# Split diagonals in the gated delta stage: two single-pass products in place of one full product

### Which function is being tuned?

```python
def _gated_delta_rule(q, k, v, beta, g):        # q, k were l2-normalised over the head
    ...
    g = jnp.cumsum(g, axis=-1)
    decay = jnp.exp(jnp.where(incl, g[..., :, None] - g[..., None, :], -jnp.inf))
    kb = k * beta[..., None]
    a_mat = jnp.where(strict, jnp.einsum('bhnid,bhnjd->bhnij', kb, k) * decay, 0.0)
    sol = lax.linalg.triangular_solve(a_mat + eye, rhs, left_side=True, lower=True, unit_diagonal=True)
    u, w = sol[..., :dv], sol[..., dv:]
    attn = jnp.einsum('bhnid,bhnjd->bhnij', q, k) * decay

    def step(state, inp):
        v_new = u_c - jnp.einsum('bhcd,bhde->bhce', w_c, state)
        o_c = (jnp.einsum('bhcd,bhde->bhce', q_c * jnp.exp(g_c)[..., None], state)
               + jnp.einsum('bhij,bhje->bhie', attn_c, v_new))
        state = (state * jnp.exp(g_last)[..., None]
                 + jnp.einsum('bhcd,bhce->bhde', k_c * jnp.exp(g_last - g_c)[..., None], v_new))
        return state, o_c
```

### What does the change do?

The inverse norms and the cumulated decays are each split into a high part, rounded to float32r, and the rest. GpSimd writes one diagonal of each part, and TensorE adds the two float32r products with a float32r copy of the matrix of ones in the same bank. VectorE makes the parts once, ahead of the stage.

```diff
--- before.py
+++ after.py
@@ -282,6 +282,11 @@
         g_oss = put("g_oss", [P, 4])
         g_oroot = put("g_oroot", [P, 4])
         g_orinv = put("g_orinv", [P, 4])
+        same_r = put("same_r", [P, P], F32R)
+        rinv_h = put("rinv_h", [P, 64], F32R)
+        rinv_l = put("rinv_l", [P, 64], F32R)
+        gcum_h = put("gcum_h", [P, NB, 4], F32R)
+        gcum_l = put("gcum_l", [P, NB, 4], F32R)
         l1_room = place[0] - l1_small
         acc = at("acc", [P, SEQ], 112 * KB)
         tmp = [at("tmpA", [P, SEQ], 116 * KB), at("tmpB", [P, SEQ], 120 * KB)]
@@ -2317,8 +2322,8 @@
         g_P = [gk(f"P{l}", 128 + l, 4, 64) for l in range(5)]
         g_BT = gk("BT", 133, 5, 4, 64)
         g_kbe = [gk(f"kbe{i}", 138 + 2 * i, 4, P) for i in range(2)]
-        g_scale = gk("scale", 142, 8, 64)
-        g_decay = gk("decay", 144, 4, 64)
+        g_scale = [at(f"g_scale{i}", [P, 8, 64], off * KB, F32R) for i, off in enumerate((142, 153))]
+        g_decay = [at(f"g_decay{i}", [P, 4, 64], off * KB, F32R) for i, off in enumerate((144, 155))]
         g_dif = gk("dif", 145, 4, 64)
         g_E = gk("E", 146, 2, 4, 64)
         g_MM = gk("MM", 148, 2, 4, 64)
@@ -2394,13 +2399,16 @@
                     pe.wait_ge(S("pb_moved"), 15)
                 pe.wait_ge(S("g_diag"), b + 1)
                 pe.wait_ge(S("g_aa"), b)
-                pe.matmul(bank(0), same[:, :], flat(g_scale[:, :, :]), start=True, stop=True).then_inc(S("g_m1"), 1)
+                pe.matmul(bank(0), same_r[:, :], flat(g_scale[0][:, :, :]), start=True, stop=False)
+                pe.matmul(bank(0), same_r[:, :], flat(g_scale[1][:, :, :]), start=False, stop=True).then_inc(S("g_m1"), 1)
 
             def spread_decay(b):
                 pe.wait_ge(S("g_atc"), b)
                 if b >= 4:
                     pe.wait_ge(S("g_y"), b - 3)
-                pe.matmul(bank(1)[:, 0:256], same[:, :], flat(g_decay[:, :, :]), start=True, stop=True).then_inc(S("g_gb"), 1)
+                pe.matmul(bank(1)[:, 0:256], same_r[:, :], flat(g_decay[0][:, :, :]), start=True, stop=False)
+                pe.matmul(bank(1)[:, 0:256], same_r[:, :], flat(g_decay[1][:, :, :]), start=False,
+                          stop=True).then_inc(S("g_gb"), 1)
 
             def key_rows(b):
                 pe.wait_ge(S("g_vb"), b + 1)
@@ -2706,7 +2714,7 @@
             def copy(o_, i_):
                 return act.activation(o_, i_, ACT.Copy)
 
-            act.wait_ge(S("g_scal"), 1)
+            act.wait_ge(S("g_scal"), 2)
             for n in range(-2, NB):
                 S_, L_, A_, O_ = 0 <= n, n + 1 in range(NB), n + 2 < NB, n >= 1
                 if L_:
@@ -2773,15 +2781,18 @@
         def gdn_pool(pool):
 
             pool.wait_ge(S("w_used"), n_ab + 24 + RING)
-            pool.wait_ge(S("g_scal"), 1)
+            pool.wait_ge(S("g_scal"), 2)
 
             def prepare(b):
                 pool.wait_ge(S("g_m1"), b)
-                pool.tensor_tensor(g_scale[:, :, :], ident_c[:, :].unsqueeze(1).broadcast_to([P, 8, 64]),
-                                   rinv[:, 8 * b:8 * b + 8].unsqueeze(2).broadcast_to([P, 8, 64]), ALU.mult)
+                for part, r in enumerate((rinv_h, rinv_l)):
+                    pool.tensor_tensor(g_scale[part][:, :, :], ident_c[:, :].unsqueeze(1).broadcast_to([P, 8, 64]),
+                                       r[:, 8 * b:8 * b + 8].bitcast(F32).unsqueeze(2).broadcast_to([P, 8, 64]), ALU.mult)
                 pool.wait_ge(S("g_gb"), b)
-                pool.tensor_tensor(g_decay[:, :, :], ident_c[:, :].unsqueeze(1).broadcast_to([P, 4, 64]),
-                                   per_row(gcum, b, 64), ALU.mult).then_inc(S("g_diag"), 1)
+                for part, r in enumerate((gcum_h, gcum_l)):
+                    last = pool.tensor_tensor(g_decay[part][:, :, :], ident_c[:, :].unsqueeze(1).broadcast_to([P, 4, 64]),
+                                              per_row(r[:, :, :].bitcast(F32), b, 64), ALU.mult)
+                last.then_inc(S("g_diag"), 1)
                 pool.wait_ge(S("g_mm"), b)
                 pool.tensor_tensor(g_MP[:, :, :, :], order_c[:, :, :].unsqueeze(2).broadcast_to([P, 2, 4, 64]),
                                    prow[:, b, :, :].unsqueeze(3).broadcast_to([P, 2, 4, 64]), ALU.mult).then_inc(S("g_mp"), 1)
@@ -3024,7 +3035,13 @@
             dve.tensor_tensor(bk[:, :, :], bk[:, :, :], rk, ALU.mult)
             dve.tensor_tensor(ekd[:, :, :], ekd[:, :, :], rk, ALU.mult)
             dve.tensor_tensor(egc[:, :, :], egc[:, :, :], rq, ALU.mult)
-            dve.tensor_scalar(outg[:, 1:2], outg[:, 0:1], 0.5, None, ALU.mult).then_inc(S("g_scal"), 1)
+            dve.tensor_scalar(outg[:, 1:2], outg[:, 0:1], 0.5, None, ALU.mult)
+            dve.tensor_copy(same_r[:, :], same[:, :])
+            dve.tensor_copy(rinv_h[:, :], rinv[:, :])
+            dve.tensor_copy(gcum_h[:, :, :], gcum[:, :, :]).then_inc(S("g_scal"), 1)
+            dve.wait_ge(S("g_scal"), 1)
+            dve.tensor_tensor(rinv_l[:, :], rinv[:, :], rinv_h[:, :].bitcast(F32), ALU.subtract)
+            dve.tensor_tensor(gcum_l[:, :, :], gcum[:, :, :], gcum_h[:, :, :].bitcast(F32), ALU.subtract).then_inc(S("g_scal"), 1)
 
         kv_wide = at("kv_wide", [P, NB, P], 120 * KB)
         kv_col = at("kv_col", [P, 2, NB], 152 * KB)
```

### Where does the old version spend its time?

The page is one execution under the profiler, slowest core; times in us unless marked ns, Lnnn a source line. Parts: engine busy times, 40 slices in busy tenths (PEclk is TensorE's granted clock), DMA queues, the critical chain, the costliest instruction groups (busy, mean ns, idle before and its releaser), DMA issues.

```text
span 2436.2 us, 33784 instructions
## 1 busy us (share of the span) xinstructions
PE 2372.8 (97%) x12922; PEld 1873.7 (77%) x12922; DVE 1686.1 (69%) x2669; ACT 1020.5 (42%) x1802; POOL 541.1 (22%) x501
## 2 busy tenths in 40 slices
PE   9999999998999999999999999989999999999998
PEld 6587778884568788888888876766878888888887
DVE  5389976865856787777655577627678777765557
ACT  5423224554654443333333444538444333333344
POOL 5025534320100043334340000000004343332000
PEclk9999988998999999999999999999999999999999
DMA  6121110010023355545486641110235455548663
GB/s 183 52 78 44 44 36 2 2 37 1 27 69 96 121 181 173 171 151 169 159 308 230 190 130 44 35 52 27 88 120 195 152 172 172 173 164 310 215 192 130
DMA packets 236271, 298.26 MB, mean 122 GB/s; under 512 B 13424, under 2 KB 175232, under 8 KB 227024
## 3 DMA queue, kind: packets, MB, share of 16 engines
q1 hardware_dynamic: 220848, 207.66, 27.7%
q0 software_dynamic: 15264, 88.45, 9.7%
HBM read 206.95 MB, written 88.60 MB: 121 GB/s over the span
## 4 chain that ended last, share of the span: by engine, by line
PE 88%; DVE 7%; ACT 3%; issue 2%; POOL 0%; DVEq 0%; ACTq 0%; POOLq 0%
PE ps L375 25%; PE ps L377 24%; PE ps L376 24%; PE ps L3092 1%; PE ps L3080 1%; PE ps L3112 1%; DVE met L2210 1%; ACT d_p L1720 1%; PE ps L2447 1%; PE ps L2461 1%; PE ps L2456 1%; PE ps L2500 1%; PE ps L1992 1%; PE ps L2509 1%; PE ps L2424 1%
## 5 line engine op out<-in xcount | busy, mean ns | idle before, releaser
L375 PE MATMUL ps<-uhi,whi 128*128 128x512 f32 x608 | 244.9, 403 | 7.9 <-DVE ulo L534 3.4
L375 PE MATMUL ps<-q_T,whi 128*128 128x512 f32 x640 | 249.2, 389 | 1.6 <-ACT upr L859 1.6
L377 PE MATMUL ps<-q_T,wlo 128*128 128x512 f32 x640 | 249.0, 389 | 0.0
L376 PE MATMUL ps<-q_T,whi 128*128 128x512 f32 x640 | 249.0, 389 | 0.0
L375 PE MATMUL ps<-q_B,whi 128*128 128x512 f32 x608 | 238.9, 393 | 2.4 <-DVE q_B L534 2.4
L375 PE MATMUL ps<-ahi,whi 128*128 128x512 f32 x616 | 240.4, 390 | 0.0
L377 PE MATMUL ps<-ahi,wlo 128*128 128x512 f32 x616 | 239.7, 389 | 0.0
L376 PE MATMUL ps<-alo,whi 128*128 128x512 f32 x616 | 239.7, 389 | 0.0
L376 PE MATMUL ps<-ulo,whi 128*128 128x512 f32 x608 | 237.0, 390 | 0.0
L377 PE MATMUL ps<-uhi,wlo 128*128 128x512 f32 x608 | 237.0, 390 | 0.0
L377 PE MATMUL ps<-q_B,wlo 128*128 128x512 f32 x608 | 236.7, 389 | 0.0
(11 more groups left out here) (473 smaller groups left out, 5078.1 us busy)
## 6 DMA issues: line engine op xcount, KB each, us to landing
wraw<-in_ffn_w_gate_dram SPq DMA_DIRECT2D x44, 512.0 KB, 5.2
wd<-in_ffn_w_down_dram POOLq DMA_DIRECT2D x22, 1024.0 KB, 7.2
w_sums<-wd POOLq DMA_DIRECT2D x22, 1024.0 KB, 5.0
wraw<-w_sums SPq DMA_DIRECT2D x40, 512.0 KB, 3.9
araw<-act_sums SPq DMA_DIRECT2D x40, 512.0 KB, 4.7
wraw<-in_ffn_w_down_dram SPq DMA_DIRECT2D x30, 512.0 KB, 5.9
araw<-acts SPq DMA_DIRECT2D x30, 512.0 KB, 6.6
wraw<-in_ab_w_in_dram SPq DMA_DIRECT2D x24, 512.0 KB, 3.8
```

The costliest lines, as they stand in the source:

```text
L375: nc.tensor.matmul(dst, wh, xh, start=start, stop=False, **kw)
L376: nc.tensor.matmul(dst, wh, xl, start=False, stop=False, **kw)
L377: return nc.tensor.matmul(dst, wl, xh, start=False, stop=stop, **kw)
```

### How long did it take before?

| | before |
|---|---|
| median of 3 runs | 2437.96 us (2431.52 to 2439.18) |
| profiled execution, its own time | 2438.17 us |
| its span in the trace | 2436.2 us |
| TensorE busy, share of the span | 2372.8 us, 97% |
| VectorE | 1686.1 us, 69% |
| ScalarE | 1020.5 us, 42% |
| GpSimd | 541.1 us, 22% |
| TensorE's share of the chain that ended last | 88% |

### What happened to the run time?

The kernel needs nearly the same time, 0.49% more.

| | before | after |
|---|---|---|
| median | 2437.55 us (20 runs, 2429.89 to 2439.18) | 2449.41 us (20 runs, 2437.99 to 2458.36) |
| ratio, 95% interval | | 1.0049, 1.0033 to 1.0064 |
| profiled execution, its own time | 2438.17 us | 2437.99 us |
| TensorE busy | 2372.8 us | 2368.1 us |
| GpSimd busy | 541.1 us | 552.0 us |

The change made the kernel slower by half a per cent, against a forecast of 2436 us, no change. The times of the changed kernel scatter: 7 of 20 executions took 2438 to 2441 us at a mean granted clock of 0.982 to 0.983, the other 13 took 2448 to 2458 us at 0.972 to 0.978. Before, no execution of 20 took longer than 2439.2 us. The execution that was profiled is the quickest of the 20, so its trace shows what the change does to the work, and not the loss.

The account below looks back on a forecast made before the run. In the gated delta stage TensorE's ordered list was taken to bound the first four periods, VectorE's counts those from about 434 us; 1.6 - 1.7 - 2.0 = -2.1 us gave 2436 us, range 2428 to 2445.

Parts of the forecast that it names:

- The two single-pass products: Each spread on TensorE: two float32r passes take about 0.46 us for norms, about 0.25 us for decays.
- The saving per block at the full clock: Spreads of blocks 2 and 3 on the chain: 0.6 and 0.4 us saved, 1.0 us per block.
- The growth of the wait: Blocks 4 to 7: TensorE's wait for VectorE behind the spreads grows from 0.5 to about 1.5 us.
- For block 1, at half clock: Block 1's spreads near half clock: about 1.1 us saved on norms and 0.6 on decays, 1.7 in all.
- The price at the start: First block of the gated delta stage: GpSimd's further diagonals hold up TensorE, about 1.6 us once.
- The forecast sum of about -2 us: Whole kernel: 1.6 - 1.7 - 2.0 = -2.1 us, less than 0.1% of the time.
- they save nothing: Blocks 4 to 7: spreads lie ahead of TensorE's wait for VectorE, so shortening them saves nothing.
- the strongest way to slower: Longer opening gap or later waits keep TensorE at half clock some 10 us more: 2448 us; slower 0.13.
- The longer gap at the start: Opening of the stage: one of two possible causes of longer half clock, adding about 10 us.

### Why was the prediction wrong?

**Main cause of the outcome.** The changed kernel took 2449.41 us, and 2437.55 before. In the periods of blocks 4 to 7 VectorE, not TensorE, sets the pace, so the shorter spreads only lengthen TensorE's wait, from 0.52 to 1.11 us per period. Behind such a wait the granted clock falls from 1.00 to 0.50 (from 2.4 to 1.2 GHz) in most executions (13 of 20, by their times), and the period takes 32.30 us instead of 23.35. In an execution of 2452.18 us this happened in two periods, from about 439 and 517 us. With the split products in blocks 4 to 7 alone the kernel took 2452.41 us; in blocks 0 to 3 alone 2438.16 us, against 2437.16 for the kernel before.

**What ended on the path, step by step.**

- The two single-pass products were taken to cost 0.46 and 0.25 us, from the 0.23 us that a pass adds in the long projections. They cost 0.66 and 0.44 us: the first pass of a pair adds 0.43 and 0.32, and only the second 0.23 and 0.12. The saving per block at the full clock was 0.6 us, not 1.0. The growth of the wait, 1.11 - 0.52 = 0.59 us, is the same number; it had been forecast at 1.0 us. Why the first pass of a pair adds more was not tested.
- For block 1, at half clock, the forecast was 1.1 us saved on the spread of norms; it went from 2.00 to 0.72 + 0.43 = 1.15 us, 0.85 saved. The spread of decays saved 1.15 - 0.51 - 0.21 = 0.43 us, forecast at 0.6.
- The price at the start was forecast at 1.6 us; the gap ahead of the first spread grew from 1.80 to 3.38 us, so this term was right. With split products and double diagonals for the first four blocks alone the kernel took 2438.16 us against 2437.16, a ratio of 1.0007 (0.9994 to 1.0019).
- The forecast sum of about -2 us can be held against the quickest execution after: from the last product of the projection to the first product that waits for VectorE it took 437.62 - 344.14 = 93.48 us, before 439.19 - 344.68 = 94.51, so 1.0 us was won, half of what was forecast.

**The step that failed.** The forecast said of blocks 4 to 7 that they save nothing and that the wait "only grows", and entered that growth as zero. The period of 23.35 us, unchanged at the full clock, bears that out as far as the work goes; but the wait was not free. It was followed in most executions by a fall of the clock that cost 8.95 us in one period, fifteen times the growth of the wait. That longer waits could hold the clock at half was named as the strongest way to slower, at 2448 us, and slower had a chance of 0.13. It deserved more: the trace of before showed that gaps in this very stage lower the clock. It stayed at full behind a gap of 1.80 us and went to half right behind the next one, of 3.06 us, from 353 to about 384 us (in the second pair of lines the granted clock stands behind the five engines, 1.00 and then 0.50):

```profile
346.48 1.10 PE L2397 MATMUL ps<-g_scale,same 128*128 128x512 f32 x2 [1.80 <-issue]
353.02 1.12 PE L2433 MATMUL ps<-ident_c,g_AA 64*64 64x64 f32 x16 [3.06 <-DVE g_AA L2858]
```

```profile
345.00:350.00 5.00, 3.48 (x24) 2.52 (x24) 3.57 (x8) 1.79 (x4) 4.73 (x10) 1.00 0.25 82
355.00:360.00 5.00, 5.00 (x34) 4.72 (x34) 2.59 (x4) 2.74 (x10) 4.37 (x4) 0.50 0.00 0
```

What a wait of 1.1 us would do, no row of before showed. The longer gap at the start, named beside it, was not the cause: it brought the lower clock forward, from 353 to about 346 us, but so it did with the split products in blocks 0 to 3 alone, where no loss clear of the noise was measured; and with one diagonal of each kind per block on GpSimd, as before the change, the kernel still took 2451.4 us.

**A wait of 1.1 us and the short spreads do it together.** With the spreads short and the wait cut to 0.17 us, by leaving out most of one of VectorE's counts per period, the clock held and the kernel took 2434.82 us. With the short products run twice (wait 0.39 us) it took 2438.19 us. With full products and a wait of 1.12 us the clock held in all 12 executions, by mean granted clocks of 0.982 to 0.987: 2440.5 us, of which the added work of VectorE is 4 x 0.6 = 2.4 us. With full products and a wait of 2.32 us it fell behind all four waits of the trace, 2480.99 us. So a longer wait alone is enough too; but that the wait's length decides whatever the spreads, the first theory of the experiments, fell by the run with 1.12 us.

The Trainium skill, "TensorE: Matmul & The Clock Gate", section "HAM oscillation — how this bites in real kernels", tells of waits for DMA, some 3 to 5 us long, between groups of products, which put TensorE's clock back to its lower level time after time. The traces agree that waits do this, here shorter ones and for VectorE: with 2.32 us the granted clock was 0.50 right behind the first wait, had returned to 1.00 before the next, and fell again behind it; in the changed kernel 1.11 us were enough in most executions.

**What stays open.** Why a third of the executions of the changed kernel (7 of 20, by their times; one of them was traced) keep the full clock through the same waits, and at which of the four waits it falls, is not shown: in one trace it fell at the first and the fourth, in another it held through two and fell at the third and the fourth. How much work would have made up for a wait of 1.11 us was not measured beyond these runs. The runs that set wait and spreads apart were made on two other chips than the slow executions that were traced, and the changed kernel itself was not run there. On the chip of the runs with doubled short products and with a wait of 1.12 us no execution lost the clock in these periods, so that chips differ in this is not excluded; on the chip of the run with 0.17 us the wait of 2.32 us did lower it.

### What carries over to other kernels?

Where TensorE already waited for another engine, making its products cheaper won nothing and lengthened the wait. If the trace shows the granted clock at half behind a gap in the same stage, as here behind 3.06 us, count that lengthening as a risk, and price it by what a period loses at the lower clock, here 8.95 us, and not by the wait. Look first at the engine that ends the wait: with part of VectorE's counting left out the same short spreads took 2434.82 us, though that run no longer does all the work. And profile an execution near the median: here the first trace was of one that lost nothing.

### What did the runs show of the hardware?

- The granted clock went from 1.00 to 0.50 right behind single waits of 1.11 us, in a stretch where TensorE was busy 8.89 of 10 us: one such fall cost 8.95 us, fifteen times the 0.6 us by which the wait had grown. What two falls cost does not add up to the loss of the execution: in one traced execution 19.4 us in the stage, but 14.2 us at the end, against the quickest one.
- With a wait of 1.12 us the clock held beside 1.06 + 0.63 us of full float32 spreads; with one of 1.11 us it fell in most executions beside 0.66 + 0.44 us of float32r ones, on another chip.
- A pair of float32r passes between small products costs more than twice a pass in a long run of them: 0.66 against 2 x 0.23 us for 512 columns.
- GpSimd writes a float32r diagonal as quickly as a float32 one, 1.04 against 1.05 us.
